# Interleaving the next head's projections with the current head's attention, and deferring the normalization, in a hybrid decoder block

**Profile.** One profiled execution on the slowest core, in us unless ns is written; L12 is line 12 of the kernel. 1 busy time (PEld: TensorE's weight loads), 2 busy tenths in 40 slices (PEclk: granted clock), 3 DMA queues, 4 the chain that ended last, 5 costly groups with the idle time before them and its releaser, 6 DMA issues. The chain is left out here.

```text
span 3217.5 us, 37153 instructions; the slowest of 8 cores (3202.0 to 3217.5 us)
## 1 busy us (share of the span) xinstructions
PE 2030.5 (63%) x11964; PEld 943.2 (29%) x11964; DVE 1293.4 (40%) x1598; ACT 1130.5 (35%) x2101; POOL 289.9 (9%) x384
## 2 busy tenths in 40 slices
PE   2468778777787864555555473168731975849774
PEld 0224233232332313333332231023310432414331
DVE  1422222222222222344444325236452995249923
ACT  1053533535335352455255304212042441144403
POOL 1110000100001010001000000100000210012110
PEclk9778788787786876666666586579965997979986
DMA  7100000000000003003000260241204754657482
GB/s 115 6 1 7 6 1 6 2 5 6 1 6 2 6 10 45 1 1 27 15 1 1 39 153 16 26 49 10 27 0 124 69 56 50 85 85 69 41 108 76
DMA packets 237260, 108.91 MB, mean 34 GB/s; under 512 B 217358, under 2 KB 221582, under 8 KB 236046
## 3 DMA queue, kind: packets, MB, share of 16 engines
q0 software_dynamic: 218496, 62.36, 19.9%
q1 hardware_dynamic: 18576, 44.17, 4.3%
HBM read 147.10 MB, written 21.76 MB: 52 GB/s over the span
## 5 line engine op out<-in xcount | busy, mean ns | idle before, releaser
L206 ACT ACTIVATE sb_PT<-ps 128x512 bf16<-128x512 f32 (+1 forms) x960 | 451.4, 532 | 533.0 <-PE ps L198 529.5
L198 PE MATMUL ps<-sb_Ybf,sb_wu 128*128 128x512 bf16 (+2 forms) x2112 | 333.1, 319 | 141.4 <-DMA sb_wu<-w_up 104.7
L198 PE MATMUL ps<-sb_PT,sb_V 128*65 128x512 bf16 (+3 forms) x960 | 389.0, 413 | 43.4 <-ACT sb_PT L206 18.6
L198 PE MATMUL ps<-sb_QT,sb_KT 71*128 71x512 bf16 (+1 forms) x960 | 397.6, 437 | 0.0
L206 ACT ACT_TABLE_LOAD x58 | 74.4, 1283 | 618.5 <-DVE sb_Y L227 357.2
L222 DVE TENSOR_SCALAR sb_OS<-sb_OS 1x512 f32<-1x512 f32 (+1 forms) x40 | 15.1, 377 | 586.3 <-ACT sb_OS L213 586.3
L198 PEld LDWEIGHTS ps<-sb_Ybf,sb_wu 128*128 128x128 bf16 x2112 | 157.3, 98 | 317.5 <-issue 158.5
L198 PEld LDWEIGHTS ps<-sb_PT,sb_V 128*65 128x65 bf16 (+1 forms) x960 | 109.5, 114 | 359.6 <-issue 354.5
L198 PE MATMUL ps<-sb_Hm,sb_wd 128*128 128x512 bf16 (+1 forms) x1056 | 166.5, 322 | 67.1 <-DMA sb_wd<-w_down 67.1
L198 PE MATMUL ps<-sb_xTb,sb_WK 128*71 128x512 bf16 x512 | 138.3, 419 | 46.1 <-DMA sb_WK<-wkp 46.1
L227 DVE SCALAR_TENSOR_TENSOR sb_Y<-sb_xr,ps 128x512 f32<-128x512 f32 (+2 forms) x88 | 49.3, 566 | 250.2 <-PE ps L198 241.0
(11 more groups left out here) (162 smaller groups left out, 3001.5 us busy)
## 6 DMA issues: line engine op xcount, KB each, us to landing
sb_wu<-w_up POOLq DMA_DIRECT2D x88, 256.0 KB, 4.6
sb_wd<-w_down POOLq DMA_DIRECT2D x16, 704.0 KB, 8.0
x2s<-sb_Y SPq DMA_DIRECT2D x8, 1088.0 KB, 4.1
sb_xTb<-xT POOLq DMA_DIRECT2D x16, 512.0 KB, 30.0
sb_xr<-xT SPq DMA_DIRECT2D x32, 256.0 KB, 4.0
sb_xr<-x2s SPq DMA_DIRECT2D x32, 256.0 KB, 3.5
mixs<-sb_mixedT SPq DMA_DIRECT2D x8, 544.0 KB, 3.2
sb_A<-mixs SPq DMA_DIRECT2D x8, 544.0 KB, 3.7
```

Of the source, the lines that this page charges most:

```text
L198: S.op('pe', lambda e: e.matmul(out, lhsT, rhs, start=start, stop=stop), r, w)
L206: S.op('act', lambda e: e.activation(out=out, in_=in_, func=func, **kw), r, w)
```

**Old kernel.**

| what | value |
|---|---|
| time, median of 2 runs | 3247.45 us (3219.16 to 3275.75) |
| profiled execution, its own time | 3219.04 us |
| profiled execution, span of its slowest core | 3217.5 us |
| TensorE matmul busy | 2030.5 us (63%) |
| VectorE busy | 1293.4 us (40%) |
| ScalarE busy | 1130.5 us (35%) |
| TensorE idle ahead of the 40 spreading matmuls, for VectorE | 190.0 us |
| exp of 128x512, mean of one | 532 ns |
| reciprocal of a 1x512 row | 3.34 us |
| load of the key weights of one head, issue to landing, median | 5.9 us |
| granted TensorE clock from 664 to 697 us (projections) | 0.96 |
| granted TensorE clock from 746 to 764 us (attention) | 0.74 |
| granted TensorE clock, 130 to 1195 us (nearly the whole stage) | 0.80 |
| busy from 664 to 795 us (one head): TensorE, ScalarE, VectorE | 102.19, 58.91, 32.46 us |

**Task.**

```python
def _forgetting_attention(q, k, v, log_f):
    scale = 1.0 / math.sqrt(d)
    c = jnp.cumsum(log_f, axis=-1)
    ...
        logits = jnp.einsum('bhqd,bhkd->bhqk', q_blk, k).astype(jnp.float32) * scale
        logits = logits + c_blk[..., :, None] - c[:, :, None, :]
        ...
        logits = jnp.where(causal, logits, -jnp.inf)
        p = jax.nn.softmax(logits, axis=-1)
        return jnp.einsum('bhqk,bhkd->bhqd', p.astype(v.dtype), v)
```

**Patch.** The projections of a head become a generator that yields once after its three weight loads and once after each of its 21 groups of matmuls. Head 0 is projected ahead of the loop. While head h is in attention, the generator of head h+1 is advanced by one at every fourth step, from step 3 of each query block, and what is left runs at the end of the head. The spreading matmul and the multiplication of a query block are put off to step 5 of the next block, also across heads; the copy, the reciprocal and the cast stay at the block's end. The score matmul runs three tiles ahead, the exp results have six buffers for four, and the copies of output and reciprocal have two for each parity. The debug copies fall away.

```diff
+                NPT = 6
+                PT = [T("PT%d" % i, [128, 512], BF16, es_f) for i in range(NPT)]
+                OS = [[T("OS%d_%d" % (p_, i), [128, 512], F32, es_f) for i in range(2)] for p_ in range(2)]
+                RR = [[T("RR%d_%d" % (p_, i), [128, 512], BF16, es_f) for i in range(2)] for p_ in range(2)]
...
-                npt = 0
-                for h in range(8):
+
+                def proj_gen(h):
                     par = h % 2
                     voff = 0 if par == 0 else 64
                     DMA('pool', WQ[par][:], wqp[h].rearrange("(c p) n -> p c n", p=128), ('WQ', par), w=[('WQ', par)])
...
+                    yield
                     for blk in range(8):
...
                         EVAC(KT[par][0:71, cs], p[0:71, :], r=[pk], w=[('KT', par)], eng='dve')
+                        yield
                     for (qs, nq) in QB:
...
+                        yield
                     for g in range(8):
...
+                        yield
+
+                npt = 0
+                nfin = [0, 0]
+                for _ in proj_gen(0):
+                    pass
+                deferred = []
+                for h in range(8):
+                    par = h % 2
+                    nxt = proj_gen(h + 1) if h + 1 < 8 else None
                     for (qs, nq) in QB:
...
-                        LOOK = 2
+                        LOOK = 3
...
+                            if step == 5:
+                                for d_ in deferred:
+                                    d_()
+                                deferred = []
+                            if nxt is not None and step % 4 == 3:
+                                next(nxt, None)
+                        fi = nfin[par] % 2
+                        nfin[par] += 1
+                        osb = OS[par][fi]
...
+                        EVAC(osb[orows, 0:nq], po[orows, 0:nq], r=[pok], w=[osk], eng='act')
...
+                        EVAC(rr[dr:dr + 1, 0:nq], osb[dr:dr + 1, 0:nq], r=[osk], w=[rrk], eng='dve')
+
+                        def fin2(h=h, par=par, qs=qs, nq=nq, osb=osb, osk=osk, rr=rr, rrk=rrk):
+                            pb, pbk = PS()
+                            if par == 0:
+                                MM(pb[0:64, 0:nq], cst[0:65, C_SBE:C_SBE + 64], rr[0:65, 0:nq], r=[rrk, 'cst'], w=[pbk])
...
+                            TT('dve', mixedT[vr, h // 2, qs:qs + nq], osb[vr, 0:nq], pb[vr, 0:nq], ALU.mult,
+                               r=[osk, pbk], w=[('mix', h // 2)])
+                        deferred.append(fin2)
+                    if nxt is not None:
+                        for _ in nxt:
+                            pass
+                for d_ in deferred:
+                    d_()
                 S.flush()
```

More of the change, by code:

```diff
@@ L323, in build_program @@
                 WV = [T("WV%d" % i, [128, NCH, 64], BF16, es_f) for i in range(2)]
-                PT = [T("PT%d" % i, [128, 512], BF16, es_f) for i in range(4)]
-                OS = [T("OS%d" % i, [128, 512], F32, es_f) for i in range(2)]
-                RR = [T("RR%d" % i, [128, 512], BF16, es_f) for i in range(2)]
+                NPT = 6
+                PT = [T("PT%d" % i, [128, 512], BF16, es_f) for i in range(NPT)]
+                OS = [[T("OS%d_%d" % (p_, i), [128, 512], F32, es_f) for i in range(2)] for p_ in range(2)]
+                RR = [[T("RR%d_%d" % (p_, i), [128, 512], BF16, es_f) for i in range(2)] for p_ in range(2)]
                 for par in range(2):
                     MEMSET('pool', V1[par][:], 0.0, w=[('V1', par)])
-                    MEMSET('pool', RR[par][:], 0.0, w=[('RR', par)])
+                    for i in range(2):
+                        MEMSET('pool', RR[par][i][:], 0.0, w=[('RR', par, i)])
                 MEMSET('pool', V1[0][:, :, 64:65], 1.0, w=[('V1', 0)])
                 MEMSET('pool', V1[1][:, :, 0:1], 1.0, w=[('V1', 1)])
-                npt = 0
-                for h in range(8):
+                def proj_gen(h):
                     par = h % 2
@@ L384, in build_program @@
                                    r=[('KT', par), ('QT', par)], w=[pSk])
-                                pt = PT[npt % 4]
-                                ptk = ('PT', npt % 4)
+                                pt = PT[npt % NPT]
+                                ptk = ('PT', npt % NPT)
                                 npt += 1
@@ L405, in build_program @@
+                            if nxt is not None and step % 4 == 3:
[3 more added lines that the diff above has]
+                        osb = OS[par][fi]
+                        osk = ('OS', par, fi)
+                        rr = RR[par][fi]
+                        rrk = ('RR', par, fi)
+                        EVAC(osb[orows, 0:nq], po[orows, 0:nq], r=[pok], w=[osk], eng='act')
                         dr = 64 if par == 0 else 0
-                        TS('dve', osb[dr:dr + 1, 0:nq], osb[dr:dr + 1, 0:nq], 1e-30, None, ALU.max,
-                           r=[('OS', par)], w=[('OS', par)])
+                        TS('dve', osb[dr:dr + 1, 0:nq], osb[dr:dr + 1, 0:nq], 1e-30, None, ALU.max, r=[osk], w=[osk])
@@ L408, in build_program @@
                         S.op('dve', lambda e, osb=osb, dr=dr, nq=nq: e.reciprocal(
[L409 to L421, removed]
+                            out=osb[dr:dr + 1, 0:nq], in_=osb[dr:dr + 1, 0:nq]), [osk], [osk])
+                        EVAC(rr[dr:dr + 1, 0:nq], osb[dr:dr + 1, 0:nq], r=[osk], w=[rrk], eng='dve')
[3 more added lines that the diff above has]
+                                MM(pb[0:64, 0:nq], cst[0:65, C_SBE:C_SBE + 64], rr[0:65, 0:nq], r=[rrk, 'cst'], w=[pbk])
+                                vr = slice(0, 64)
+                            else:
+                                MM(pb[:, 0:nq], cst[0:1, C_SBO:C_SBO + 128], rr[0:1, 0:nq], r=[rrk, 'cst'], w=[pbk])
+                                vr = slice(64, 128)
+                            TT('dve', mixedT[vr, h // 2, qs:qs + nq], osb[vr, 0:nq], pb[vr, 0:nq], ALU.mult,
+                               r=[osk, pbk], w=[('mix', h // 2)])
```

**After the run.** The edit saved 6.5% of the run time.

| | before | changed |
|---|---|---|
| time, median | 3239.54 us (10 runs) | 3014.75 us (11 runs) |
| ratio to before, 95% interval | | 0.9352 [0.9307, 0.9396] |
| profiled execution, its own time | 3219.04 us | 3012.10 us |
| the attention stage, first projection to last multiplication | 1073.7 us | 877.1 us |

The change made the kernel 6.5% faster. Of the 207 us between the two profiled executions 197 lie in the stage that the diff touches. The prediction was 2910 us, with 3000 us as its upper end: the direction held, the size did not.

What follows compares the result with a forecast made beforehand. The prediction took TensorE to bound the attention stage: 33 + 7 x 94 + 68 = 759 us against 1065 us, 306 us less. With other stages unchanged, 3219 us becomes about 2910 us, between 2830 and 3000 us.

Steps and rivals of the forecast that it cites:

- TensorE sets the pace: Attention stage: TensorE stays the limit at 77 us a head, against 59 us for the exp.
- the clock would stay high for longer: Attention stage: TensorE's clock stays mostly high, so 512 columns go in 0.22 us rather than 0.43 us.
- The work at full speed: Each head: about 33 us of projections and 44 us for 104,448 attention columns, 77 us together.
- 532 ns for an exp of 512 columns: Fast part of a query block: ScalarE's exp of 512 columns takes 532 ns and limits the pair of matmuls.
- The way to the slower side: Attention stage: small handshakes keep TensorE's clock low throughout; stage 1208 us, kernel about 3360 us; chance of slower 0.03.
- the first head's own projections: Start of the attention stage: projections of the first head, 33 us.
- seven heads of 94 us: Attention stage: seven heads at 94 us each, against 133.1 us a head before.
- a last one of 68 us: End of the attention stage: the last head takes 68 us.
- stall at the head's start: Narrow first block: weights asked for at step 3, used about 1.5 us later, landing after 5.9 us; some 6 us per head.
- slow stretch behind it: After the weight stall at each head's start, TensorE runs slow, costing 5 us more per head.
- the short waits of the later blocks and the exp's pace: Rest of each head: later blocks' short waits and the last 30 steps at the exp's pace add some 6 us.

Runs made afterwards that it cites:

- the last and densest kernel: The changed kernel with the put-off product at step 12 instead of 5, plus each head's three weight loads issued a head earlier: 2909.52 us in one profiled execution.

**Why the direction was right and the size wrong.**

**The main cause of the gain is the deferral.** Before, TensorE stood idle for 190.0 us at the ends of 40 query blocks, until the reciprocal chain was through. With the product and multiplication put off to step 5 of the next block, and nothing interleaved, those waits measured 57.2 us and the kernel was about 160 us faster (3052 to 3057 us against 3212 to 3215 us). With the projections interleaved and nothing put off, the waits stayed at 190.7 us and the kernel was 60 to 70 us faster (ratio 0.978). Both together took 207 us off in the profiled executions, a little less than the sum. Put the other way: taken out of the full change, the deferral costs about 142 us and the interleaving about 42 us. The third tile of lookahead with the six exp buffers, which was in all of these, gave 0.2% alone. The Trainium skill, "Perfetto Trace Analysis", section "Optimization Strategy", says that interleaving stretches with different busiest engines may help. The runs agree, but the idle time of one dependency was worth more than twice as much.

**What held.** The forecast said that TensorE sets the pace in this stage, that the change adds no work and that the clock would stay high for longer. The work at full speed (2.4 GHz) is 75.1 us a head, where 77 us was supposed. The forecast's 532 ns for an exp of 512 columns is in truth the mean over all widths; those of 512 columns started about 0.5 us apart where they followed closely, and this changes no term. The granted clock over the stage rose from 0.80 to 0.88. The way to the slower side, handshakes that keep the clock low throughout, did not come: the time at the low level (1.2 GHz) halved, from 435 to 216 us. The Trainium skill, "TensorE: Matmul & The Clock Gate", section "HAM oscillation — how this bites in real kernels", tells of a kernel that waits at each tile and so starts each next one slow. The traces agree as far as waits go: with nearly all long waits gone (the product at step 12 and the weights loaded a head earlier) the clock was 0.95 and 75 us were spent at the low level.

**What failed.** The forecast made the stage 33 us for the first head's own projections, seven heads of 94 us and a last one of 68 us, 759 us in all; it measured 871.6 us. A head's 94 us were 77 of work, 6 of stall at the head's start, 5 of slow stretch behind it, and 6 for the short waits of the later blocks and the exp's pace. The second to the seventh head measured 106.4 us on average. Their parts in us, from TensorE's records (rounding leaves 0.2 us):

| term | forecast | measured |
|---|---|---|
| work | 77 | 75.1 |
| stall at the head's start | 6 | 4.1 |
| low clock level | 5 | 9.3 |
| later blocks' waits and the exp's pace | 6 | 17.7 |

The step that failed is the last term, with the slow stretches that go with it: it let the deferral hide nearly all of the reciprocal in the blocks after the head's start, and left only short waits there. Step 5 comes too early. After the last product of a block TensorE needs only some 3.2 us for the next block's first steps, while the chain of copy, reciprocal and cast takes 5.5 us. So ahead of the put-off product a wait of 2.0 to 2.3 us stays in three later blocks of a head, 6.7 us a head; 5.2 us of it are put down to the reciprocal and the rest to a copy behind it. The remaining 11 us are some 5 us of waits for exp and mask, and small spacings, in which the exp's pace shows. Nearly every wait was followed by a slow stretch: of 26 waits of 1.5 to 2.6 us in the stage, 25 had one within 8 us. The forecast charged one a head where there were several: 9.3 us for 5. Over the whole stage the waits for the reciprocal outside the seven head starts come to 50 us, and the low level cost 83.5 us where seven times 5 us was charged. The last head has no projections to fill it and measured 84.6 us where 68 us was supposed; 11.9 us of it are waits for the reciprocal and 16.2 us the low level. Six heads that were 12.4 us over, the first with its own projections 22 us over and the last 17 us over make the 113 us by which the stage missed its forecast.

**The experiment bears the diagnosis out in part.** With the put-off product moved from step 5 to step 12 the waits for the reciprocal fell from 72.4 to 7.1 us and the kernel took 2956 us, 56 us less, and not the 100 us that had been expected of it. The extra at the low level fell only from 83.5 to 63.4 us. The reciprocal (3.34 us) still stands on VectorE ahead of the copies that free banks of PSUM, the memory that matmuls write to, so TensorE waited 25 us for copies where it had been 10 us, and the weight loads' wait, until then hidden behind the other, showed at 34 us. With the loads issued a head earlier as well the time was 2909.5 us. That this is the forecast's 2910 us is chance: it is another kernel, which reached it with two further changes. The forecast's stall for the weights was thus right in mechanism, 4.7 to 5.1 us a head once it stood alone, but in the kernel as changed it overlapped the reciprocal's wait and cost about 1 us a head after the first.

**What stays open.** The split of the slow stretches by cause is not settled: the extra at the low level follows the waits, but not one for one. In the last and densest kernel 7 of 13 waits of 1.5 to 2.2 us had no slow stretch within 8 us, and with the lookahead alone the extra rose from 149.9 to 173.5 us at the same waits for the reciprocal. The copies' wait was not taken away; moving the reciprocal or the copies to another engine was not tried.

**What to carry to other kernels.**

Putting a dependent instruction off helps by the distance that it is put off, so count what the waiting engine does in between (here 3.2 us) against the whole chain (here 5.5 us). A long instruction on an in-order helper engine delays twice: through its own result, and through everything queued behind it, such as the copies that free PSUM. When a phase is interleaved into another, issue its loads one phase earlier.

**What the runs showed of the hardware that was not expected.**

A wait of 1.9 us or 2.3 us could already be followed by a stretch at the low clock level, but was not always: after 1.90 us of idleness eight matmuls of 512 columns took 2.70 us in place of 1.89 us. And the clock took back part of a gain without any new wait: with three tiles of lookahead for two, and the waits for the reciprocal the same 190 us, the time at the low level rose from 435 to 487 us and left 7 us of a 32 us gain. The reciprocal of one row of 512 took 3.34 us, eight times the 0.42 us of the cast of the same row, or of the maximum that is taken of it first.
